# The chunk recurrences' states computed inside the attention stage, with attention ahead of mixing, in a two-layer hybrid backbone

### Which function is being tuned?

```python
def chunk_state_scan(decay, incr, s0):
    def step(s, inp):
        d, u = inp
        return d * s + u, s
...
dC = jnp.einsum('bclh,bclhk,bclhv->bchkv', e, k, v)                                   # mLSTM
dS = jnp.einsum('bclh,bclhn,bclhp->bchnp', jnp.exp(AL[:, :, None] - Acum) * dt, Bh, xh)  # Mamba-2 SSD
dS = jnp.einsum('bclhk,bclhv->bchkv', kk * jnp.exp(GL[:, :, None] - G), v)            # HGRN2
...
def diff_attend(q, k, v, lam):
    s = jnp.einsum('bqhmd,bkhmd->bhmqk', q, k).astype(F32) * (DA_QK ** -0.5)
    p = jax.nn.softmax(s, axis=-1)
    w = p[:, :, 0] - lam * p[:, :, 1]
    return jnp.einsum('bhqk,bkhv->bqhv', w, v)
```

### Which lines change?

The states stage is dropped as a stage of its own, and the order becomes gates, attention, mixing, output. Its walk now runs inside attention's prologue, with PSUM banks 4 to 7, while the first maxima keep two pairs of banks (0 to 3) in place of three. All 18 tiles of queries and keys are now transposed ahead of the first maximum. Then each step of the walk is followed on TensorE and VectorE by its share of the 40 maxima (2 or 3 a step). The walk's loads have nine buffers in place of four: three of their own, and six in PS, which may be filled once the transposes have read the raw queries and keys. The transfers of the attention values are issued behind the first three steps' loads, in four transfers and not in eighteen.

```diff
-PRO = (0, 2, 6)
+PRO = (0, 2)
...
+    OWN, RING, NLOAD = 3, 4, 7
+    WIN = OWN + 6
+    walk = range(len(WALK) - 1)
+    end_walk = len(walk)
...
+    beside = [[m for m in range(len(prologue)) if m * end_walk // len(prologue) == n] for n in walk]
...
+        spare = [PS[:, 4 * b:4 * b + 4] for b in range(WIN - OWN)]
+        key = [k.sb(c, f"key{b}", [P, 256])[:] for b in range(OWN)] + [a[:, 0, 0:256] for a in spare]
...
+        wk = Turns(k, c, [(("sum", n), 4) for n in walk] + [(("ml_hg", n), 5 + n % 2) for n in walk]
+                   + [(("ss", n), 7) for n in walk], "walk")
...
     @block.sync
+                for n in range(OWN):
+                    walk_in(n)
+                for lo, hi in parts:
+                    sp.dma_start(va[:, lo:hi].rearrange("p t h w -> p t (h w)"),
+                                 k.u[lo:hi, :, OFF["da_v"]:OFF["da_v"] + 256].rearrange("t p n -> p t n")) \
                         .then_inc(s["v_in"], 16)
...
+                sp.wait_ge(w_["walk_sets"], 2)
+                for n in walk[OWN:WIN]:
+                    walk_in(n)
+                for n in walk[WIN:]:
+                    wk.wait(sp, ("ml_hg", n - WIN))
+                    wk.wait(sp, ("ss", n - WIN))
+                    sp.wait_ge(w_["weighted"], n - WIN + 1)
+                    sp.wait_ge(w_["updated"], n - WIN + 1)
+                    walk_in(n)
...
     @block.vector
+                def keyed(n):
+                    walked(dve, n)
+                    dve.wait_ge(w_["exps_done"], n + 1)
+                    if n >= 2:
+                        wk.wait(dve, ("ml_hg", n - 2))
+                    V.tensor_tensor(kh[n % 2][:], kk[n % WIN], eh[n % 2][:], ALU.mult).then_inc(w_["keyed"], 1)
...
+                for n in walk:
+                    keyed(n)
+                    for m in beside[n]:
+                        first_maximum(m)
+                    if n:
+                        update(n - 1)
+                update(end_walk - 1)
...
     @block.scalar
+                for n in walk:
+                    wk.wait(act, ("sum", n))
+                    if n >= 2:
+                        act.wait_ge(w_["keyed"], n - 1)
+                        act.wait_ge(w_["updated"], n - 1)
+                    b = wk[("sum", n)]
+                    A(eh[n % 2][:], b[:, 0:256], ACT.Exp)
+                    wk.release(A(gh[n % 2][:], b[:, 256:258], ACT.Exp), ("sum", n))
+                    wk.freed(act, ("sum", n))
+                    act.sem_inc(w_["exps_done"], 1)
+                    if n >= 1:
+                        stored(n - 1)
...
     @block.tensor
+                def first_maximum(m):
+                    q, a, pr = prologue[m]
+                    if m >= 2:
+                        pe.wait_ge(s["pro_read"], m - 1)
                     for j in range(2):
+                        ins = scored(k.bank[PRO[m % 2] + j], 0, q, a, 2 * pr + j)
                     ins.then_inc(s["pro_mm"], 1)
...
+                keys(range(NT))
...
+                decays(0)
+                pe.wait_ge(s["key_copied"], NT)
+                for n in walk:
+                    if n + 1 < end_walk:
+                        decays(n + 1)
+                    for m in beside[n]:
+                        first_maximum(m)
+                    increments(n)
...
-            stages.append([(f"gates{l}", gates, (l,)), (f"states{l}", states, (l,)), (f"mixing{l}", mixing, (l,)),
-                           (f"attention{l}", attention, (l,))])
+            stages.append([(f"gates{l}", gates, (l,)), (f"attention{l}", attention, (l,)), (f"mixing{l}", mixing, (l,))])
```

More of the change, by code:

```diff
@@ L1066, with __init__ @@
 class Turns:
-    def __init__(self, k, c, uses):
+    def __init__(self, k, c, uses, name="bank"):
         self.k, self.bank, self.nth = k, {}, {}
@@ L1074, in __init__ @@
             self.nth[job] = self.count[b] = self.count.get(b, 0) + 1
-        self.full = {b: k.sem(c, f"bank{b}_full") for b in self.count}
-        self.free = {b: k.sem(c, f"bank{b}_free") for b in self.count}
+        self.full = {b: k.sem(c, f"{name}{b}_full") for b in self.count}
+        self.free = {b: k.sem(c, f"{name}{b}_free") for b in self.count}
     def __getitem__(self, job):
@@ L1103, in skew @@
     return bass.AP(a.tensor, a.offset + offset, [list(a.ap[0])] + dims)
[L1106 to L1241, removed]
-                    else:
-                        act.dma_start(k.st[TILES[n][1]], S[n % RING][:]).then_inc(s[f"st_stored{n % RING}"], 16)
-                act.wait_ge(s["memsets"], 1)
-                for n in steps:
-                    bk.wait(act, ("sum", n))
-                    if n >= 2:
-                        act.wait_ge(s["keyed"], n - 1)
-                        act.wait_ge(s["updated"], n - 1)
-                    b = bk[("sum", n)]
-                    nc.scalar.activation(eh[n % 2][:], b[:, 0:256], ACT.Exp)
-                    bk.release(nc.scalar.activation(gh[n % 2][:], b[:, 256:258], ACT.Exp), ("sum", n))
-                    bk.freed(act, ("sum", n))
-                    act.sem_inc(s["exps_done"], 1)
-                    if n >= 1:
-                        store(n - 1)
-                store(last - 1)
-                store(last)
-                for b in range(RING):
-                    act.wait_ge(s[f"st_stored{b}"], 16 * len(range(b, last + 1, RING)))
-            @block.tensor
-            def _(pe):
-                T = nc.tensor.matmul
-                def sums(n):
-                    loaded(pe, n)
-                    bk.take(pe, ("sum", n))
-                    b, lf = bk[("sum", n)], fi[n % IN]
-                    T(b[:, 0:256], tri[:, 2 + TILES[n][0]], lf[:, 0:256], start=True, stop=True)
-                    for p in range(2):
-                        ins = T(b[:, 256 + p:257 + p], lf[:, p * P:(p + 1) * P], ones[:, 0:1], start=True, stop=True)
-                    bk.done(ins, ("sum", n))
-                def increments(n):
-                    pe.wait_ge(s["weighted"], n + 1)
-                    pe.wait_ge(s["keyed"], n + 1)
-                    bk.take(pe, ("ml_hg", n))
-                    b = bk[("ml_hg", n)]
-                    for h in range(H):
-                        o = slice(64 * (h % 2), 64 * (h % 2) + 64)
-                        T(b[o, (h // 2) * 65:(h // 2) * 65 + 65], kp[n % 2][:, h * DH:(h + 1) * DH], va[n % IN][:, h],
-                          start=True, stop=True)
-                        ins = T(b[o, 130 + (h // 2) * 64:194 + (h // 2) * 64], kh[n % 2][:, h * DH:(h + 1) * DH],
-                                fi[n % IN][:, 256 + h * DH:256 + (h + 1) * DH], start=True, stop=True)
-                    bk.done(ins, ("ml_hg", n))
-                    bk.take(pe, ("ss", n))
-                    for g in range(2):
-                        ins = T(bk[("ss", n)][:, g * P:(g + 1) * P], xb[n % IN][:, 256 + g * P:256 + (g + 1) * P],
-                                xw[n % 2][:, g * P:(g + 1) * P], start=True, stop=True)
-                    bk.done(ins, ("ss", n))
-                pe.wait_ge(s["consts_in"], 16)
-                pe.wait_ge(s["memsets"], 1)
-                sums(0)
-                for n in steps:
-                    if n + 1 < last:
-                        sums(n + 1)
-                    increments(n)
-        k.clear(list(s.values()) + bk.sems())
@@ L1979 @@
 PTB = 4
-PRO = (0, 2, 6)
+PRO = (0, 2)
 def attention(k, l):
     nc = k.nc
+    ahead = CT if l == DEPTH - 1 else 0
+    WALK = [(0, t) for t in range(ahead)] + [(1, t) for t in (*range(CT - 1, -1, -1), *range(NT - 1, CT - 1, -1))]
+    OWN, RING, NLOAD = 3, 4, 7
+    WIN = OWN + 6
+    walk = range(len(WALK) - 1)
+    end_walk = len(walk)
     lam_init = 0.8 - 0.6 * math.exp(-0.3 * l)
@@ L2069, in attention, with walked @@
         ones = k.sb(c, "ones", [P, DQ])
+        spare = [PS[:, 4 * b:4 * b + 4] for b in range(WIN - OWN)]
+        key = [k.sb(c, f"key{b}", [P, 256])[:] for b in range(OWN)] + [a[:, 0, 0:256] for a in spare]
+        kk = [k.sb(c, f"kk{b}", [P, 256])[:] for b in range(OWN)] + [a[:, 0, 256:512] for a in spare]
+        fi = [k.sb(c, f"fi{b}", [P, 512])[:] for b in range(OWN)] + [a[:, 1] for a in spare]
+        xcb = [k.sb(c, f"xcb{b}", [P, 512])[:] for b in range(OWN)] + [a[:, 2] for a in spare]
+        vx = [k.sb(c, f"vx{b}", [P, H, 65])[:] for b in range(OWN)]             + [a[:, 3, 0:260].rearrange("p (h w) -> p h w", h=H) for a in spare]
+        gt = [k.sb(c, f"gt{b}", [P, GW])[:] for b in range(OWN)] + [a[:, 3, 260:260 + GW] for a in spare]
+        eh = two("eh", [P, 256])
+        gh = two("gh", [P, 2])
+        kp = two("kp", [P, 256])
+        xw = two("xw", [P, 256])
+        kh = two("kh", [P, 256])
+        S = [k.sb(c, f"S{b}", [P, STW]) for b in range(RING)]
+        zeros = k.sb(c, "zeros", [P, STW])
+        tri = k.sb(c, "tri", [P, 4, P])
+        w_ = k.sems(c, "tri_in walk_sets exps_done weighted keyed updated "
```

(170 more changed lines are left out.)

### What did one profiled run look like?

How to read it: one execution, slowest core, us unless ns; L and a number is a source line. 1 busy time by engine, 2 the same in 40 slices (tenths; PEclk the granted TensorE clock), 3 DMA queues, 4 the chain that set the end, 5 groups by cost and what they waited for, 6 DMA issues and landing times. The chain is left out here.

```text
span 5988.8 us, 75051 instructions
## 1 busy us (share of the span) xinstructions
PE 5438.1 (91%) x26062; PEld 2873.6 (48%) x26096; DVE 2914.2 (49%) x4931; ACT 1677.3 (28%) x4031; POOL 2310.4 (39%) x1691
## 2 busy tenths in 40 slices
PE   3999999977988799998989999999578879999979
PEld 1444444536777433332435544444367754333334
DVE  0344454454777655551113455455557765555212
ACT  0111111111344244444002212212123332444411
POOL 0022122123444279998001112121234434999910
PEclk7999999986999899999999999999779987999989
DMA  8233323227222100000532333332452220000032
GB/s 303 71 102 100 102 96 104 95 96 220 86 96 96 64 1 8 8 6 12 238 114 93 105 100 102 102 100 96 138 182 96 91 72 18 1 8 8 4 126 84
DMA packets 386809, 530.67 MB, mean 89 GB/s; under 512 B 115106, under 2 KB 272602, under 8 KB 380102
## 3 DMA queue, kind: packets, MB, share of 16 engines
q1 hardware_dynamic: 360726, 453.14, 23.0%
q10 hardware_dynamic: 19728, 40.41, 1.8%
q0 software_dynamic: 6048, 33.11, 1.5%
HBM read 372.15 MB, written 154.08 MB: 88 GB/s over the span
## 5 line engine op out<-in xcount | busy, mean ns | idle before, releaser
L586 PE MATMUL psum<-group_W,projection_hT 128*128 128x512 f32 (+4 forms) x5016 | 1952.9, 546 | 5.9 <-DVE projection_hT L699 5.7
L586 PEld LDWEIGHTS psum<-group_W,projection_hT 128*128 128x128 f32 x5016 | 948.4, 190 | 973.7 <-issue 932.3
L2163 POOL TENSOR_TENSOR attention_PS<-attention_PS 128x1024 f32<-128x1024 f32 x548 | 1265.2, 2352 | 82.6 <-ACT attention_PS L2296 74.3
L2209 DVE TENSOR_REDUCE attention_mxp<-psum 128x1 f32<-128x512 f32 (+1 forms) x1016 | 654.4, 686 | 542.0 <-PE psum L2345 542.0
L441 POOL TENSOR_TENSOR projection_cx<-projection_cx,projection_cw 128x768 f32<-128x768 f32 x102 | 189.0, 1853 | 1685.0 <-DMA projection_cw<-in_ss_conv_w 1685.0
L2296 ACT ACTIVATE attention_PS<-psum 128x512 f32<-128x512 f32 (+1 forms) x1168 | 630.6, 591 | 718.1 <-PE psum L2399 687.6
L2345 PE MATMUL psum<-attention_QK 32*128 32x512 f32 (+1 forms) x2592 | 778.3, 629 | 8.6 <-DVE attention_mxp L2198 5.8
L2393 PE MATMUL psum<-attention_QK 32*128 32x512 f32 x2336 | 664.7, 643 | 0.0
L2411 PE MATMUL psum<-attention_PS,attention_va 128*64 128x512 f32 x2336 | 628.4, 617 | 0.0
L650 ACT ACTIVATE projection_ut<-psum 128x256 f32<-128x256 f32 (+2 forms) x322 | 127.5, 407 | 1421.2 <-PE psum L586 1412.0
L2529 PE MATMUL psum<-output_W,output_yT 128*128 128x512 f32 x1088 | 477.4, 597 | 21.3 <-DMA output_W<-in_w_out 21.3
(11 more groups left out here) (344 smaller groups left out, 6130.6 us busy)
## 6 DMA issues: line engine op xcount, KB each, us to landing
u<-projection_ut SPq DMA_DIRECT2D x240, 256.0 KB, 2.0
projection_cx<-xbc SPq DMA_DIRECT2D x306, 128.0 KB, 2.2
projection_cw<-in_ss_conv_w SPq DMA_DIRECT2D x102, 384.0 KB, 4.5
mixing_hg<-u SPq DMA_DIRECT2D x34, 1024.0 KB, 5.0
modulation_wm<-in_w_mod SPq DMA_DIRECT2D x12, 2048.0 KB, 8.6
group_W<-in_w_in SPq DMA_DIRECT2D x8, 2316.0 KB, 33.4
output_y<-y SPq DMA_DIRECT2D x34, 512.0 KB, 4.6
group_W<-in_w_in POOLq DMA_DIRECT2D x6, 2316.0 KB, 28.9
```

The lines of the kernel that those rows point to most:

```text
L586: ins = nc.tensor.matmul(ps[n % RING][:, lo - c0:lo - c0 + w], hT[b][:, q], W[q][:, lo:lo + w], start=(q == 0), stop=(q == KT - 1))
L2163: G.tensor_tensor(SA[x % 2][:, rs, 0:w], one[:, rs, 0:w], PT[i % PTB][:, rs, 0:w], ALU.add) \
L2209: bk.release(V.tensor_reduce(mxp[x % 2][:, q:q + nn, 2 * pr + j, a], bk[job, j][:, 0:nn * (hi - lo)].rearrange("p (q n) -> p q n", q=nn), ...
```

### What were the times without the change?

| | us |
|---|---|
| median of 3 runs | 5987.77 (5977.72 to 5989.83) |
| the profiled execution | 5990.59 |
| its span in the trace | 5988.8 |
| PE busy in the span | 5438.1 (91%) |
| DVE busy | 2914.2 (49%) |
| POOL busy | 2310.4 (39%) |
| ACT busy | 1677.3 (28%) |

### What was expected?

The prediction took states stage and attention prologue, one after the other, as the bound, 321 us over both layers; merged stretches of 137 + 145 = 282 us give 39 us less, so 5950 us, range 5928 to 5980 us.

### Faster or slower?

Slower: a run takes 0.78% more time than it did.

The kernel became slower: 6028.9 us median (6026.62 to 6036.17, 4 runs) against 5985.4 us for the kernel before in the same runs, a ratio of 1.0078 with a 95% interval of [1.0066, 1.0091]. The forecast was 39 us less; measured were 43.5 us more.

The account below looks back on a forecast made before the run.

Parts of the forecast that it names:

- What bounds the kernel there: In each layer, states stage and attention prologue run one after the other on the path, together 321 us.
- The opening of the stretch: Start of each merged stretch: about 9 us until the first transposes, then 16 us for 18 tiles of transposes.
- Loads nine steps ahead should not hold the walk: In the merged walk, the loads, issued nine steps ahead, should not hold it; no time was given.
- The ceiling: Walk with maxima, no overlap within a step: 3.77 us a step plus 1.14 us a maximum, 110 and 118 us.
- the 106 and 114 us that were forecast: Expected times of the steps with their 40 maxima in the first and second layer, near the ceiling's side.
- VectorE waits in every step for the exponentials, which themselves wait for its last update: In the merged walk, a reason given for landing near the ceiling's side, at about 106 and 114 us.
- TensorE may stay at the half clock: In the merged walk, a second reason given for about 106 and 114 us; no size of its own.
- The rival named beforehand: TensorE at lower clock, increments behind maxima, walk waits up to 9 us a step: 386 us, 6053 us; slower 0.07.

### Why was the prediction wrong?

The main cause of the measured outcome is the order on VectorE. In each step of the walk the state update came after the step's row maxima, while TensorE needed that update before it could go on to the next step's scores. It needed it in two ways: the SSD increments had a single PSUM bank, which the update frees, and the decay sums had a single bank that is freed by exponentials which waited for the update. In the kernel before, the states stage had two banks for each of them (0 and 1 for the sums, 4 and 5 for the increments). Each of the two ways is a closed loop of waits: TensorE waits for VectorE's update, and that stands behind maxima which wait for TensorE. So each step took the latencies of both streams one behind the other, mostly 8.71 us with two maxima and 10.99 us with three, with TensorE and VectorE idle for 2.9 and 4.4 us of the 8.71. With the update moved ahead of the maxima, and nothing else changed, the kernel took 5920.1 us in place of 6028.9 us; the kernel before takes 5984 us beside it.

- What bounds the kernel there, two stretches of a layer one after the other on the path: right. States and attention's prologue took 320.6 us before (153.3 + 167.3), and after the change the one stretch that replaced them took 352.0 us, which explains 31.4 of the 39.8 us by which the profiled execution's span grew.
- The opening of the stretch, about 25 us for loads and transposes: right; in the first layer the first exponential came 23 us after the first transfer. (In the kernel before, only eight tiles were transposed ahead of the first maxima, and the others between maxima.)
- Loads nine steps ahead should not hold the walk: right. TensorE waited for a load once in each layer's walk, for 0.6 and 2.3 us. With the update moved ahead of the maxima the first load into the probabilities' space came later than TensorE needed it, and TensorE waited 7.3 and 5.5 us for it, so this holds for the long steps only.
- The ceiling, no overlap within a step (3.77 us for a step of the walk plus 1.14 us for each maximum), 110 and 118 us for the walks: this is the step that failed. Measured were 150 and 155 us. Both figures are pitches of streams that were pipelined, each with its next scores, sums and exponentials already under way. A pitch is no ceiling for a mixture: where one stream's buffer is freed behind the other's work, each turn pays latencies in full. In the step of 8.71 us the first reduction came 2.1 us after its scores began, and two maxima were done 4.5 us after that beginning, where two pitches are 2.3 us; the decay sums and increments stood in front of them. Even with all maxima put behind the walk, where the streams hardly overlap, the two stretches took 329 us against 352 us interleaved. That run also shows the 1.14 us to be too small a price there: the 40 maxima took 66 and 63.5 us, 1.65 and 1.59 us each, with two pairs of banks and granted clocks of 0.50 and 0.52. The prediction put the loss of the third pair at nothing. But two pairs did not make the slowdown: with the update moved ahead of the maxima, and the same two pairs, the walks took 102 and 93 us, less than the 106 and 114 us that were forecast.
- "VectorE waits in every step for the exponentials, which themselves wait for its last update": seen, but only as a symptom. With a third buffer of exponentials these waits left the steps and the kernel took 6032 us, no less. The prediction followed this wait on VectorE and did not ask which banks TensorE needs from the same update.
- TensorE may stay at the half clock: the granted clock was 0.58 and 0.61 over the two stretches, between the levels of 1.2 and 2.4 GHz, and 0.50, the level of 1.2 GHz, in the step of 8.71 us. But it was in part a result: with TensorE's instructions in the same order and only VectorE's order changed it was 0.76 and 0.87. How much time the lower clock then cost was not isolated.
- The rival named beforehand, waits that add up to 9 us a step and increments queued behind maxima: that was nearly what happened (150/17 = 8.8 and 155/19 = 8.1 us a step), but it began from the clock and did not name the loops of waits. A slower kernel deserved far more than a chance of 0.07, since the diff showed the SSD increments and the decay sums on one bank each where the states stage had two.

Cutting one loop alone shows how the two stand beside each other. With only the SSD part of the update ahead of the maxima the kernel took 5983 us, with only a third buffer of exponentials 6032 us, and with both 5924 us. The Trainium skill states in "PSUM — Partial Sum Buffer", section "Engine vs sequencer instructions", that matmuls start and complete in program order; the trace agrees, as no score of a next step was written while the increments before it waited, 2.86 us in the step of 8.71 us. The Trainium skill says in "PSUM — Partial Sum Buffer", section "PSUM bank collisions raise a hardware error", that two engines may not touch one bank and quadrant at once, even at different columns; by that the half of the bank that the SSD increments leave free could not be written while VectorE reads the other half. No run here shows it.

About 8 of the 39.8 us are not explained by the walk. The rest of attention was 4.2 us longer than before in the first layer and 2.6 us in the second (5.0 and 4.4 us with the update put first), and the first layer's gates began 2.0 us later, behind code that the change does not touch. What makes these was not tried and stays open.

### What carries over to other kernels?

Where two streams are interleaved on the same engines, follow each buffer once round: who frees it, what stands ahead of that in the freeing engine's order, and whether that in turn waits for the engine that needs the buffer. If the loop closes, add its latencies, not the pitches that each stream had alone, and put the instruction that frees a buffer ahead of the other stream's work: here that one exchange in VectorE's order was worth 109 us. When a merge loses PSUM banks, count which of its streams went from two buffers to one: here the SSD increments and the decay sums did, and cutting only one of the two loops gave 46 us or nothing.

### What did the runs show of the hardware?

The granted clock changed with VectorE's order alone. The same TensorE instructions in the same order were granted 0.58 and 0.61 in the two stretches when each step made TensorE wait for an update, and 0.76 and 0.87 when the update stood ahead of the maxima. The kernel was then 25 us faster than the removed waits were estimated to be worth at the lower clock; that the clock made this difference is argued, not isolated. Nor do long waits alone mark the lower level: where the maxima ran by themselves behind the walk, TensorE was busy for 59.6 of 66.0 us and was granted 0.50.

Maxima that took 1.15 us each with three pairs of banks, at a granted clock of 0.64 in that piece of the second layer's prologue (six in 6.88 us), took 1.70 us each with two pairs at 0.50 when they ran behind the walk, where VectorE waited 1.05 us for scores at every second one. How much of that is the pairs and how much the clock no run here divides.
